# First MLP layer by seven block products, row sums moved into attention, h pieces spread over two stages

### What does this kernel compute?

```
h  = modulate(rmsnorm(x), sh1, sc1);  proj = h @ w_in + b_in       # q, k, v, u, two gates
y_attn = window_attention(q, k, v) @ w_attn_proj
y_ssm  = glu(gelu(s5(u))) @ w_ssm_proj
x  = x + g1 * ((sigmoid(gate_a) * y_attn + sigmoid(gate_s) * y_ssm) @ w_out)
h2 = modulate(rmsnorm(x), sh2, sc2)
x  = x + g2 * (square(relu(h2 @ w_ff1)) @ w_ff2)                   # 2048 -> 8192 -> 2048
out = rmsnorm(x)
```

### Which lines change?

- In groups 1 to 3, f1 too is formed by seven block products (M1 to M7) of 2 x 2 blocks of w_1 and h2. VectorE makes weight sums for each product and, once in each half, during f2 of group 0, the sums of h2. ScalarE copies M2 and applies relu to four blocks, two of which it also squares; VectorE squares the other two.
- The token-major squares are halved in width (16 x 1024 columns), run on ScalarE every fourth step of attention, and their loads go out before it.
- Of the sixteen h pieces, six stay in w_out and ten go into f1 of group 0. Four output buffers in place of two.
- The scratch for DMA descriptors shrinks from its default to 4096 bytes; `xtb` and `xq` move into the room.

```diff
+DMA_RINGS, XQ = 4096, 4352
-X_AT = {6 * n + 4 + s: (n, s) for n in range(4) for s in range(4)}
+X_WO = {4 * k + 6: k for k in range(6)}
+X_F1 = {2 * k - 4: k for k in range(6, 16)}
+SP_WO = {1: 0, 19: 1}
+SP_F1 = {9: 2, 17: 3}
...
+    nc = bass.Bass("TRN2", target_bir_lowering=False, dynamic_dma_scratch_size=DMA_RINGS)
...
-    xtb = [buf("xtb%d" % i, T0 + 8192 * i, [128, 2048], F32) for i in range(2)]
-    xq = [buf("xq%d" % i, RC + 4096 * i, [128, 4, 256], F32) for i in range(3)]
+    xtb = [buf("xtb%d" % i, XQ + 4096 * i, [128, 1024], F32) for i in range(3)]
+    xq = [buf("xq%d" % i, XQ + 4096 * i, [128, 4, 256], F32) for i in range(3)]
...
             load(flat(FIR, 4), FIR_d, fir_in, p)
+            for i in range(0 if p else 16):
+                if i >= 3:
+                    e.wait_ge(a_sq.sem, a_sq.at(("xt", i - 3)))
+                load(xtb[i % 3][:], dram["xt"][i // 2][:, i % 2 * 1024:i % 2 * 1024 + 1024], xt_in[i % 3], i)
             e.wait_ge(mm_g.sem, mm_g.at((p, 63)))
...
# TensorE: one product, now for both layers
-            def product7(p, gq, j):
+            def product7(p, kind, gq, j):
...
+                if kind == "f1":
+                    mmb = mm_b1
+                    by_d, by_e = (a_hid, (p, gq, j, 0)), (a_hid, (p, gq, j, 1))
+                    c21, c12 = (a_rl, (p, gq, j, "C21")), (a_rl, (p, gq, j, "C12"))
+                    s1_, s2_, s5_ = ((lambda kc, x=x: x[kc][:]) for x in (H2P1, H2P2, H2P5))
+                    a11, a22 = (lambda kc: h2[p][:, kc, lo]), (lambda kc: h2[p][:, 8 + kc, hi])
+                    s6_, s7_ = (lambda kc: h2[p][:, kc, hi]), (lambda kc: h2[p][:, 8 + kc, lo])
...
+                part("M4", D, lambda kc: W[:, 8 + kc, 0:128], a22)
                 ws("Y3")
+                t.wait_ge(d_r.sem, d_r.at((kind, p, gq, j)))
+                part("M3", E, lambda kc: W[:, kc, 128:256], a11)
+                t.wait_ge(c21[0].sem, c21[0].at(c21[1]))
+                ws("X7")
+                part("M7", D, x7_, s7_)
+                t.wait_ge(c12[0].sem, c12[0].at(c12[1]))
+                ws("X6")
+                part("M6", E, x6_, s6_)
...
+                for ig, (m, hf) in enumerate(() if gq else F1_FIRST):
...
+                for j in range(8 if gq else 0):
+                    product7(p, "f1", gq, j)
                 for j in range(8):
-                    product7(p, gq, j)
+                    product7(p, "f2", gq, j)
...
# ScalarE: squares in attention; a product of the first layer
+                if p == 0 and s_ % 4 == 0 and s_ < 64:
+                    i = s_ // 4
+                    a.wait_ge(xt_in[i % 3].sem, xt_in[i % 3].at(i))
+                    a.activation(out=xtb[i % 3][:], in_=xtb[i % 3][:], func=AF.Square, accum_out=ssh[:, i // 2, i % 2:i % 2 + 1]).then_inc(
+                        a_sq.sem, a_sq.up(("xt", i)))
...
+                for j in range(8 if gq else 0):
...
+                    m2_copy("f1", mm_b1, gq, j)
+                    a.wait_ge(mm_b1.sem, mm_b1.at((p, gq, j, "M4")))
...
+                    a.activation(out=rl[1 - j % 2][:], in_=pb[SETS[j % 2][0]][:], func=AF.Relu).then_inc(a_rl.sem, a_rl.up((p, gq, j, "C21")))
+                    a.wait_ge(mm_b1.sem, mm_b1.at((p, gq, j, "M3")))
+                    a.wait_ge(d_hid.sem, d_hid.at((p, gq, 2 * j, 1)))
+                    a.activation(out=rl[1 - j % 2][:], in_=pb[SETS[j % 2][1]][:], func=AF.Relu).then_inc(a_rl.sem, a_rl.up((p, gq, j, "C12")))
+                    for e2, (b, o) in enumerate(((SETS[j % 2][0], A11[p]), (SETS[j % 2][1], A22[p]))):
+                        a.wait_ge(d_pre.sem, d_pre.at((p, gq, j, e2)))
+                        a.activation(out=pb[b][:], in_=pb[b][:], func=AF.Relu).then_inc(a_rl.sem, a_rl.up((p, gq, j, e2)))
+                        a.wait_ge(a_rl.sem, a_rl.at((p, gq, j, e2)))
+                        a.activation(out=o[:, j, :], in_=pb[b][:], func=AF.Square).then_inc(a_hid.sem, a_hid.up((p, gq, j, e2)))
...
# VectorE: sums of h2 during f2 of group 0; a product of the first layer
+            def h2_sums(kc):
...
+                for name, o, x, y, op in (("P2", H2P2[kc][:], b21, b22, A), ("P5", H2P5[kc][:], b11, b12, A), ("P1", H2P1[kc][:], b11, b22, A),
+                                          ("P7", b12, b12, b22, S), ("P6", b21, b21, b11, S)):
+                    tt(o, x, y, op).then_inc(d_hs.sem, d_hs.up((p, kc, name)))
...
+            def units1(gq, j):
+                D, E, F = SETS[j % 2]
+                tmp = rl[j % 2]
+                then = ("f1", gq, j + 1) if j < 7 else ("f2", gq, 0)
...
+                if j:
+                    hidden_sums(gq, j - 1)
+                middle("f1", gq, j)
+                square(A21[p][:, j, :], "C21", (p, gq, 2 * j, 1))
+                wsum(then, "X1")
+                square(A12[p][:, j, :], "C12", (p, gq, 2 * j + 1, 0))
+                done("f1", gq, j, "M7")
+                v.wait_ge(d_t.sem, d_t.at(("f1", p, gq, j)))
+                tt(pb[D][:], pb[D][:], tmp[:], A).then_inc(d_pre.sem, d_pre.up((p, gq, j, 0)))
+                wsum(then, "X7", "Y4")
+                done("f1", gq, j, "M6")
+                tt(pb[E][:], pb[E][:], tmp[:], A).then_inc(d_pre.sem, d_pre.up((p, gq, j, 1)))
+                wsum(then, "X6", "Y3")
```

More of the change, by code:

```diff
@@ L71, in mlp_banks @@
             n += 1
[L72 to L75, removed]
+        for i in range(32):
+            bank["f1", p, i] = n % 5
+            n += 1
     return bank
@@ L286, in emit @@
     h_in = sig("h_in")
-    xt_in = [sig("xt_in%d" % i) for i in range(2)]
+    xt_in = [sig("xt_in%d" % i) for i in range(3)]
     xq_in = [sig("xq_in%d" % i) for i in range(3)]
-    h_stored = [sig("h_stored%d" % i) for i in range(2)]
+    h_stored = [sig("h_stored%d" % i) for i in range(4)]
     fir_out, wa_out, wc_out, rot_out = (sig(n) for n in ("fir_stored", "wa_stored", "wc_stored", "rot_stored"))
@@ L413, in sp @@
                         keep(k - 2)
-                e.wait_ge(mm_f1.sem, mm_f1.at((0, 3, 31)))
-                for i in range(2):
-                    e.wait_ge(h_stored[i].sem, h_stored[i].at(14 + i))
+                e.wait_ge(mm_b1.sem, mm_b1.at((0, 3, 7, "M6")))
+                for i in range(4):
+                    e.wait_ge(h_stored[i].sem, h_stored[i].at((4, 5, 14, 15)[i]))
                 load(h[1][:], H_d, h_in, 0)
@@ L535, in pool @@
             for gq in range(4):
-                o1 = f1_order(gq)
+                o1 = F1_FIRST
                 for j in range(8):
-                    load(("f1", p, gq, j), dram["w_1"][gq * 8 + j], mm_f1, (p, gq, o1.index((2 * j + 1, 1))),
+                    frees = (mm_b1, (p, gq, j, "M6")) if gq else (mm_f1, (p, gq, o1.index((2 * j + 1, 1))))
+                    load(("f1", p, gq, j), dram["w_1"][gq * 8 + j], *frees,
                          slots=(4, ) if (gq, j) == (0, 3) else (0, 1, 2))
@@ L935, in pe @@
                     ada(3, ADA_M[m // 2], 7)
[L937 to L938 removed]
+            def product7(p, kind, gq, j):
+                i = tile((kind, p, gq, j))
                 W = ring[i]
                 D, E, F = SETS[j % 2]
+                lo, hi = slice(0, 512), slice(512, 1024)
+                if kind == "f1":
[5 more added lines that the diff above has]
+                    s6_, s7_ = (lambda kc: h2[p][:, kc, hi]), (lambda kc: h2[p][:, 8 + kc, lo])
+                else:
+                    mmb = mm_f2
+                    by_d, by_e = (d_f2, (p, gq, 2 * j, 0)), (d_f2, (p, gq, 2 * j + 1, 1))
+                    c21, c12 = (d_f2, (p, gq, 2 * j, 1)), (d_f2, (p, gq, 2 * j + 1, 0))
+                    s1_, s2_, s5_, a11, a22, s6_, s7_ = (
+                        (lambda kc, x=x: x[:, kc, :]) for x in (P1_, P2_, P5_, A11[p], A22[p], A21[p], A12[p]))
                 def ops(kc, name):
@@ L954, in product7 @@
                 b11, b22 = (lambda kc: W[:, kc, 0:128]), (lambda kc: W[:, 8 + kc, 128:256])
                 x1_, x6_, x7_ = (lambda kc: X1[:, kc, :]), (lambda kc: X6[:, kc, :]), (lambda kc: X7[:, kc, :])
-                if j == 0:
+                if kind == "f2" and j == 0:
                     ops(6, "P6")
[L958 to L962, removed]
+                    fill(D, by_d)
+                    part("M2", D, b11, s2_, range(7), True)
+                    fill(E, by_e)
+                    part("M5", E, b22, s5_, range(7), True)
+                    fill(F, (d_t, (kind, p, gq, j)))
@@ L963, in product7 @@
                     ws("X1")
-                    part("M1", F, x1_, P1_, range(7), True)
+                    part("M1", F, x1_, s1_, range(7), True)
                     ops(7, "P2")
-                    part("M2", D, b11, P2_, (7, ))
+                    part("M2", D, b11, s2_, (7, ))
                     ops(7, "P5")
-                    part("M5", E, b22, P5_, (7, ))
+                    part("M5", E, b22, s5_, (7, ))
                     ops(7, "P1")
-                    part("M1", F, x1_, P1_, (7, ))
+                    part("M1", F, x1_, s1_, (7, ))
```

(138 more changed lines are left out.)

147 lines of the change are left out of this document (76 added, 71 removed).

### What did one profiled run look like?

The page is one execution under the profiler, slowest core; times in us unless marked ns, Lnnn a source line. Parts: engine busy times, 40 slices in busy tenths (PEclk is TensorE's granted clock), DMA queues, the critical chain, the costliest instruction groups (busy, mean ns, idle before and its releaser), DMA issues.

```text
span 3351.7 us, 50665 instructions; the slowest of 8 cores (3323.4 to 3351.7 us)
## 1 busy us (share of the span) xinstructions
PE 3096.2 (92%) x17196; PEld 1476.7 (44%) x17196; DVE 1924.8 (57%) x3988; ACT 886.2 (26%) x1965; POOL 201.5 (6%) x332
## 2 busy tenths in 40 slices
PE   2567999999689999999999999999999999999996
PEld 1354444443334444444444545454444444444442
DVE  7566766556254553735538576657454735537367
ACT  2445255541253101011012135550141011010121
POOL 1510000000000000000000000000000000000000
PEclk9878999999889999999999999999999999999998
DMA  9982657879993544444446872426424444444444
GB/s 190 224 220 89 114 100 116 144 146 239 200 182 61 92 80 78 83 81 82 85 91 119 205 149 51 77 51 151 101 38 88 85 79 77 88 76 87 78 77 125
DMA packets 59385, 377.02 MB, mean 112 GB/s; under 512 B 5888, under 2 KB 14080, under 8 KB 22912
## 3 DMA queue, kind: packets, MB, share of 16 engines
q0 software_dynamic: 37584, 267.67, 45.6%
q1 hardware_dynamic: 21552, 106.11, 10.0%
HBM read 613.09 MB, written 28.31 MB: 191 GB/s over the span
## 4 chain that ended last, share of the span: by engine, by line
PE 82%; DMA 7%; DVE 5%; ACT 3%; issue 2%; DVEq 0%; POOL 0%; SPq 0%; ACTq 0%; POOLq 0%
PE pb L996 29%; PE pb L947 22%; PE pb L884 13%; PE pb L616 5%; PE pb L928 3%; DMA ring_a<-w_ada 2%; DMA xq<-x 2%; PE pb L932 1%; PE pb L843 1%; PE pb L895 1%; DMA xst<-xp 1%; PE pb L634 1%; PE pb L906 1%; PE pb L845 1%; DMA ring_m<-w_m 1%
## 5 line engine op out<-in xcount | busy, mean ns | idle before, releaser
L996 PE MATMUL pb<-hh,ring 128*128 128x512 bf16 x4096 | 897.4, 381 | 14.6 <-ACT hh L1317 11.8
L996 PEld LDWEIGHTS pb<-hh,ring 128*128 128x128 bf16 x4096 | 401.2, 98 | 509.0 <-issue 33.5
L1389 DVE TENSOR_TENSOR A<-rl 128x512 bf16<-128x512 f32 x256 | 177.1, 692 | 573.2 <-ACT rl L1357 573.0
L884 PE MATMUL pb<-h,ring 128*128 128x512 bf16 x2048 | 464.1, 380 | 0.0
L1357 ACT ACTIVATE rl<-pb 128x512 f32<-128x512 f32 x256 | 152.7, 596 | 771.1 <-PE pb L996 771.1
L1397 DVE SCALAR_TENSOR_TENSOR xr<-pb,mod,xr 128x512 f32<-128x512 f32 x320 | 239.3, 748 | 182.7 <-PE pb L996 122.1
L884 PEld LDWEIGHTS pb<-h,ring 128*128 128x128 bf16 x2048 | 199.5, 98 | 240.6 <-issue 1.9
L947 PE MATMUL pb<-A,ring 128*128 128x512 bf16 x1024 | 231.4, 379 | 3.7 <-ACT rl L1371 3.7
L947 PE MATMUL pb<-sum,ring 128*128 128x512 bf16 x1024 | 232.8, 379 | 1.8 <-ACT rl L1357 1.8
L996 PE MATMUL pb<-mg,ring 128*128 128x512 bf16 x1024 | 230.0, 386 | 3.9 <-DMA ring<-w_o 3.8
L947 PE MATMUL pb<-A,wsum 128*128 128x512 bf16 x1024 | 231.6, 379 | 1.8 <-DVE xr L1397 1.8
(11 more groups left out here) (311 smaller groups left out, 3436.3 us busy)
## 6 DMA issues: line engine op xcount, KB each, us to landing
ring<-w POOLq DMA_DIRECT2D x128, 1024.0 KB, 8.7
ring_a<-w_ada POOLq DMA_DIRECT2D x48, 1024.0 KB, 13.8
xst<-xp SPq DMA_DIRECT2D x8, 2048.0 KB, 18.3
ring<-w_ga POOLq DMA_DIRECT2D x16, 1024.0 KB, 9.9
ring<-w_gs POOLq DMA_DIRECT2D x16, 1024.0 KB, 9.7
xr<-x SPq DMA_DIRECT2D x8, 2048.0 KB, 17.5
ring<-w_o POOLq DMA_DIRECT2D x16, 1024.0 KB, 14.2
out<-xr SPq DMA_DIRECT2D x32, 512.0 KB, 8.4
```

Source lines behind the costliest of these rows:

```text
L884: mm = t.matmul(pb[s_ % 2][:], lhsT=ring[i][:, kc, mc * 128:(mc + 1) * 128], rhs=h[p][:, kc, hf * 512:(hf + 1) * 512], start=kc == 0, stop ...
L996: mm = t.matmul(pb[b][:], lhsT=ring[i][:, kc, mc * 128:(mc + 1) * 128], rhs=src[:, kc, cols], start=kc == 0, stop=kc == 15)
L1389: return v.tensor_tensor(out=out, in0=in0, in1=in1, op=op)
```

### What were the times without the change?

| | before |
|---|---|
| time, median of 3 | 3352.93 us (3352.47 to 3354.09) |
| profiled execution, its own time | 3353.36 us |
| its span on the slowest core (core 2) | 3351.7 us |
| spans of the 8 cores | 3323.4 to 3351.7 us |
| mean granted TensorE clock of the cores | 0.972 to 0.978 |
| TensorE matmul busy | 3096.2 us, 92% |
| VectorE / ScalarE / GpSimd busy | 1924.8 / 886.2 / 201.5 us |
| chain that ended last | PE 82%, DMA 7%, DVE 5%, ACT 3%, issue 2% |

### What did the forecast say?

The prediction took TensorE to set the pace where the change acts. Its terms, 83 - 6 + 38 - 3 = 112 us faster (block products, layer changes, w_out, attention), gave 3241 us, range 3212 to 3272.

### Did it help?

Faster: a run takes 3.7% less time than it did.

The changed kernel takes 3228.12 us (median), the kernel before 3352.7 us in the same session: ratio 0.9627, 95% interval 0.9608 to 0.9646, about 125 us faster. The profiled execution took 3227.26 us, with spans of 3196.4 to 3225.7 us over the cores.

A forecast was written before the change was run, and what follows sets the result against it.

The forecast's parts named there:

- the larger gain: First layer f1, six groups: block products cut each from 512 to 448 matmuls, 83 us, all on the path.
- Step 1: f1 of six groups, three per half: 64 fewer matmuls each at 0.216 us saves 83 us.
- Step 2: New f1 groups: 9.7 us VectorE and seven ScalarE passes fit beside 12.1 us TensorE; layer changes cost 6 us.
- Step 3: First half's w_out: fewer pieces, no squares' input before it; 38 of 52 us over the second half's taken back.
- Step 4: Ten of sixteen h pieces leave the first half's w_out; no cost was counted for f1 of group 0.
- Step 5: Attention pays 3 us for 16 ScalarE squares and a late first load; the smaller scratch is priced at 0.
- The way to lose that the forecast named: New f1 products: relu chains hold TensorE over 2.8 us in each of 48, losing 135 us, 3376 us; slower 0.03.

### Why was the prediction right?

**Main cause.** The forecast was 3241 us, 112 us faster; the kernel came to 3228 us, 125 us faster. The mechanism named for the larger gain holds; of the smaller terms several were mis-sized or left out, and part of the closeness is luck, as the steps below show. The cause of most of it is the arithmetic that was left out: the MLP's first layer, f1, issues 448 matmuls in place of 512 in each of six groups and takes 96.7 us in place of 111 (group 2 of the first half). With the direct form put back, and all else as changed, the MLP stages behind f1 of group 0 took 723.0 us in the first half and 625.7 in the second (up to the last f2), as in the kernel before (723.3 and 625.8), in place of 680.6 and 583.3; with the block products alone added to the kernel before, they took 681.2 and 582.9. So these stages are worth 85 us in either company.

**Step 1, six groups by 64 matmuls of 0.216 us, 83 us.** Right; 85.2 measured. One group is 448 matmuls in 96.7 us, 215.8 ns each, at a granted clock of 1.00, the level of 2.4 GHz. The Trainium skill, page "TensorE: Matmul & The Clock Gate", section "Wait — 56ns, not 53.3ns?", gives 215.7 ns from start to start at 512 columns once the clock is up; the trace agrees.

**Step 2, VectorE and ScalarE fit beside TensorE; 1 us for each change of layer, 6 us.** The first part was right, the price was not. In f1 of group 2 VectorE was busy 68.34 of 96.70 us and ScalarE 30.64. The forecast had 9.7 us of VectorE for each product (its terms, 3.4 + 2.1 + 4.1, make 9.6); the durations by form in that stage add up to 74.8 us, 9.3 for each of eight products, and the busy time is less because records of neighbouring instructions overlap. Over the seven MLP stages behind f1 of group 0 in the first half TensorE waited 2.3 us in all on core 2: 0.4 us at each of the four changes into the second layer, none at the three into the first. The kernel before had waited 5.6 us in the same stages. VectorE idled 17.2 us before squares in f1 and f2 of group 2 without holding TensorE. In the code the two sets of three banks alternate, so a bank rests for a product of 12 us before it is wanted; that this is what keeps the waits so short is argued, not shown.

**Step 3, the row sums leave, w_out takes back 38 of 52 us.** w_out gave 36.7 us (161.5 to 124.8). TensorE's idle time in it fell from 35.4 us to 4.9, averaged over the cores. The forecast blamed the wait for the spread of the row roots (dgm), and put it down to pieces of x that were still in flight. The chain on core 2 of the kernel before bears that out (start us, us, what):

```profile
885.45 37.82 DMA xq<-x
...
923.36 0.06 DVE xq L1389
...
925.77 0.42 DVE dgm L1389
926.20 0.25 issue
926.44 1.19 PE pb L605 x2
```

A load of a piece took 37.8 us; VectorE stood before it, and the diagonal for the spread came next in its order. A second wait had no term of its own:

```profile
PE pb L564 <- DMA ring_a<-w_ada: 10.3, 1, 10.3
```

Here TensorE waited for a tile of w_ada, the weights of the modulation; in the changed kernel this wait is 4.8 us.

The forecast gave pieces and squares no shares. With the squares alone put back behind attention, in the new half-size loads, w_out took 158.2 us and the kernel 3262.6; with only their 8 MB loaded again there, unused, 143.7 and 3248.3; with all pieces in w_out and two output buffers, 149.1 and 3240.6. Put back one by one, squares (+34) and pieces (+12) come to more than the 35 us that the whole of this part is worth; so the two overlap. With the squares behind attention, spreading the pieces gains nothing clear of noise: the kernel before with the block products alone, pieces all in w_out, has a ratio to the kernel before of 0.973, the one with the squares back and the pieces spread 0.9732 (these two differ in the size of the squares' loads too). With the squares in attention the same spreading, with four output buffers for two, is worth 12 us.

The forecast also had no term for the merge, though it said that 8 MB leave it: the merge gave 8.9 us, 95.0 to 86.1. TensorE's waits for weight tiles in it went from 7.9 us to 0.1. They stayed away in the run with the squares and their 8 MB put back behind attention in half-size loads (merge 85.5 us), but of those loads six of sixteen went out only as the merge ended; whether the size of the loads or the lesser traffic is the cause stays open.

Part of the cost of w_out was clock, not waiting: on core 2, before, it ran 165 us at a granted clock of 0.88 with 127 us of matmul; after, 126 us at 0.97 with 121 us. TensorE had stood idle in several places, 20.6 us the longest, and came back at the lower of its two levels, 1.2 GHz (0.50 of full speed), before it rose to the upper one, 2.4 GHz. On core 2 of the kernel before, just behind that wait:

```profile
928.00:930.00 2.00, 2.00 (x7) 0.63 (x6) 1.18 (x2) 2.00 (x5) 0.00 (x0) 0.50 0.88 266
...
934.00:940.00 6.00, 6.00 (x29) 2.72 (x28) 3.50 (x5) 2.38 (x5) 0.53 (x1) 1.00 0.91 155
```

The columns are the stretch, its length, the busy time of TensorE, its weight loads, VectorE, ScalarE and GpSimd, the granted clock, the DMA share and GB/s.

The Trainium skill, page "DMA: Bandwidth & Descriptors", section "Issuing engines are not separate DMA queues", says that transfers started by different engines run on the same 16 DMA engines and interleave. The traces agree. Loads issued by SyncE delayed a weight tile issued by GpSimd: on core 2 TensorE waited 14.7 us for w_ada in w_out when the 8 MB were loaded again there, and 4.8 us without them.

**Step 4, ten pieces in f1 of group 0 are free.** They had no term in the sum, and this is the step that missed: that stage grew from 125.3 to 132.8 us on average, and with all pieces in w_out it took 120.0. That the merge's 8.9 us, left out as well, make up for these 7.5 is luck. The chain of waits on core 2 (start us, us, what), ahead of the 13.3 us in which TensorE stood:

```profile
1004.42 0.59 ACT stg L1355
1005.08 25.04 DMA H_d<-stg
1030.20 0.13 ACT stg L1355
...
1039.38 0.97 ACT rl L1383 x2
1040.40 0.09 issue
1040.57 0.43 DVE dgm L1440
1041.00 0.24 issue
1041.24 1.19 PE pb L602 x2
```

A store of one piece took 25 us to land; ScalarE stood before the buffer that it held; its relu, next in its order, came late, with it VectorE's square and the dgm queued behind that, and TensorE, which had reached the spread of the roots, waited. The clock fell during the wait too. On core 2, the stretches just before, around and behind it (columns as above):

```profile
1010.00:1025.00 15.00, 15.00 (x72) 6.80 (x70) 4.19 (x8) 3.15 (x6) 1.06 (x2) 1.00 1.01 172
1025.00:1042.00 17.00, 3.68 (x16) 1.78 (x15) 6.24 (x12) 6.07 (x12) 0.00 (x0) 0.72 0.72 186
1042.00:1060.00 18.00, 18.00 (x81) 7.49 (x79) 6.69 (x12) 6.69 (x13) 1.06 (x2) 0.88 0.74 158
```

In the first of these stretches, while the store was under way, the DMA engines were busy for all of their time (1.01). Whether another order of stores and loads would remove the wait was not tried.

**Step 5, attention pays 3 us, the scratch nothing.** Attention of the first half grew by 1.2 us. The smaller scratch alone came to a ratio of 0.9985 (0.9971 to 1.0): at most 0.3% faster, not slower.

**The way to lose that the forecast named,** relu chains holding TensorE for 2.8 us in each of 48 products, did not come: TensorE's waits on ScalarE were 1.6 us over the first half's seven MLP stages behind f1 of group 0, and all of them were for the copy of M2 at the start of a second layer, none for a relu.

The 13 us between forecast and outcome are, within a microsecond, the 6 us of layer changes that never came, 2 us more from the stages with the block products, 2 us more from merge, w_out, f1 of group 0 and attention together (8.9 + 36.7 - 7.5 - 1.2 = 36.9, forecast 35), and 2.5 us by which the first projection starts earlier on average; that start differs by more between the cores of one execution.

### What carries over to other kernels?

Where TensorE is busy for all of a stage at the full clock, matmuls left out come back as time one for one, as long as the other engines' added work fits beside each product: 384 matmuls of 0.216 us are 83 us, and 85 came back. Here the PSUM banks also rest for a whole product. Side work that prepares a later stage is cheap where nothing on the path waits for it: here 8 MB of loads and sixteen squares cost 1.2 us in attention and over 30 us around w_out. In-order engines carry a late transfer on to work that has nothing to do with it, so after such a move look for the same wait in the stage that took the work over.

### What did the runs show of the hardware?

The scratch for DMA descriptors could shrink to 4096 bytes with no loss (ratio 0.9985, interval up to 1.0), with 37584 packets on the software queue in the kernel before as in the changed one. VectorE adds 128x512 floats in place in PSUM in 0.696 us, the time it needs with its output in SBUF (0.69 us); ScalarE's relu in place in PSUM takes 0.582 us, and 0.597 us with its output in SBUF. A 256 KB store took 2.4 to 28.9 us to land in the same kernel (core 2, sixteen stores); the one followed above took 25 us and the DMA engines were busy all the time in the 15 us of it that were looked at (1.01).
